# One encoder layer on one core: new tile order in the projection, one score plane, key remainders and the low gate plane on GpSimd

## The chip, the cores and the metric

One Trainium2 chip; the program runs on one of its cores. A core has TensorE (PE, matrix products; PEld is its weight load), VectorE (DVE), ScalarE (ACT), GpSimd (POOL), SyncE (SP) and 16 DMA engines. The metric is the device time of one execution, in microseconds (us).

## The reference

One encoder layer over 1024 + 256 tokens of width 1024: a token mixer (gated linear attention in two directions, and a Fourier branch, merged by gates), layer norm, a channel mixer that picks 16 of 16384 experts for each of 8 heads and token, layer norm. Cut to what the change touches:

```python
h = x @ w_in                                  # q, k, v, r, af, ab, f in one projection
o_fwd = gla_one_direction(q, k, v, log_af, strict=False)
o_bwd = rev(gla_one_direction(rev(q), rev(k), rev(v), rev(log_ab), strict=True))
...
scores = jnp.where(mask, scores, 0.0)         # lower triangle, or strictly upper in the other direction
o_intra = jnp.einsum('bhncs,bhnsv->bhncv', scores, vc)
...
o = rms_norm(o_fwd + o_bwd) * silu(r);  fr = jnp.real(jnp.fft.fft2(fg, axes=(1, 3)))
...
qh = (xb @ w_pq).reshape(t, PEER_HEADS, 2, PEER_QDIM // 2)
s = jnp.einsum('thpc,hpkc->thpk', qh, peer_keys)
s_top, i_top = lax.top_k(s, PEER_TOPK)        # 16 best keys in each half
...                                           # 16 best pairs: idx (expert), g (softmax gate)
a = gelu(einsum('td,ted->te', xb, peer_u[idx]));  out = einsum('te,ted->td', g * a, peer_v[idx])
```

## The kernel before

The kernel runs nine stages one behind the other, each a function with its own streams of instructions for the engines, and a barrier of all engines after each (`R.release`): `project`, `gated_attention`, `fourier`, `merge`, `mix_norm`, `best_keys`, `best_pairs`, `dense_gates`, `experts`. Order inside a stage is written out by hand with semaphores. A product in full precision is three products of f16 halves (`hi_lo`, L126 to L128), so most operands are split: ACT writes the high half, DVE the remainder.

**project.** After v come 13 tiles of 128 columns (`tile(n)`, n = 0 to 12; 24 products for each of three blocks of 512, 512 and 256 tokens). In order they are the gate ranks (0), q and k (1 to 4, kept in `R.proj`), r (5 to 8) and f (9 to 12); r and f leave through `p_leaving` to `rf_scratch`. ACT empties a tile's blocks (`evacuate`, L247) and makes the high half of the weights of tile n + 2 (`w_split`, L236), DVE the low half (L306); PE waits for it before tile n + 2.

**Ahead.** Beside this three streams prepare the experts' second table: `peer_v` is 128 planes of 128 x 1024. For each plane ("unit") POOL issues a load into a ring of four buffers (L87), ACT writes the high half (`high`, L95), DVE the low half (`low`, L100), POOL issues the store to `v_scratch` (L105). `project` handles `V_EARLY` = 56 units (8 before the tiles, then four for each tile, placed between the blocks' evacuations), `merge` the other 72. At its end POOL waits for its last stores.

**gated_attention.** The masked scores of the two directions are two planes of `a_probs` (first index `dr`); `masked` copies them under a mask into zeroed planes (L560), `out` multiplies v with each plane (L690, L692) and adds the states' part (L695).

**fourier.** For each of four groups: `fold`, `channels`, and `time` with three blocks of tokens (n = 0 to 11 in all): ACT scales a block (L811) and makes its high half (L814), DVE its low half (L843).

**best_keys.** For m = 0 to 15: PE projects (`project_half`), ACT copies out and makes the high half (L1245), DVE the remainder (`queries`, L1293), PE scores, DVE finds the 16 best (`top`).

**dense_gates.** Gates of 768 tokens become a dense 128 x 128 table for each token, as a product of two one-hot operands. For each group of eight tokens ("octet", 96 in all) DVE does four f16 operations of 128 x 1024, all with two tensors in SBUF: `hot_i` (L1762, is_equal), `hot_j` (L1765, is_equal), and `hot_g`, `hot_i` times the high (L1768) and the low (L1769) part of the gate; then it waits for its own last one. PE does 16 products per octet (L1784, L1785), ACT empties PSUM (L1798), SP stores. Elsewhere POOL multiplies or adds only at L1636 and L1939; it issues its DMAs and copies indices (L1929) in `experts`.

Of the kernel before, what the change touches and what calls it, by code (L numbers as in the profile page):

```python
# [69 lines left out]
V_EARLY = EXPERTS // P - KO * V_TILE  # L70


class Ahead:
# [33 lines left out]
    def moves(self, pool, A, count):  # L107
# [4 lines left out]
        with pool.Fori(0, turns) as i:  # L112
            for r in range(lot):
                self.store(pool, lot * i + r, r % self.slots)
                self.load(pool, A, lot * i + (r + ring), r % ring)
# [4 lines left out]
        for o in range(self.slots):  # L120
            pool.wait_ge(self.v_out[o], 16 * (count // self.slots))
# [15 lines left out]
def project(nc, A, R):  # L137


    with ExitStack() as c:  # L140
        sb = lambda n, s, d: c.enter_context(nc.sbuf_tensor(n, s, d))
        sem = R.semaphore
        N_TILES, FIRST_OUT = NM + 1 + HEADS + GROUPS, NM + 1
# [21 lines left out]
        START, HEAD, EACH = 8, 12, 4  # L165
# [5 lines left out]
        assert HEAD + EACH * (N_TILES - 2) >= V_EARLY  # L171
# [14 lines left out]
        def _(sp):  # L186
# [24 lines left out]
            for n in range(2, N_TILES):  # L211
                load(NV + n, n % 2, A["w_proj"][n])
                if n - 3 >= FIRST_OUT:
                    store(n - 3)
            for n in range(N_TILES - 3, N_TILES):
                store(n)
            sp.wait_ge(stored, 32)
            for r in range(3):
                sp.wait_ge(left_out[r], 16 * len([n for n in range(FIRST_OUT, N_TILES) if n % 3 == r]))

        @block.scalar
        def _(act):
# [57 lines left out]
            for n in range(1, N_TILES):  # L280
                evacuate(n)
                if n + 2 < N_TILES:
                    w_split(n + 2)
                if n <= 4:
                    soft_part(n - 1)

        @block.vector
        def _(dve):
# [39 lines left out]
            for n in range(1, N_TILES):  # L328
                if n + 2 < N_TILES:
                    w_split(n + 2)  # L330
                for r in units_of(n):
# [73 lines left out]
def gated_attention(nc, A, R):  # L405
# [3 lines left out]
    with ExitStack() as c:  # L409
# [10 lines left out]
        probs = sb("a_probs", [P, 2, 2, TT, P], f32)  # L420
# [112 lines left out]

        @block.vector
        def _(dve):
# [61 lines left out]
            sums(0)  # L597
            sums(1)
            dve.memset(eps[:], RMS_EPS)
            dve.memset(ones[:], 1.0).then_inc(made, 1)  # L600
            dve.memset(probs[:, 0].rearrange("p b c d -> p (b c d)"), 0.0)
            gated(0)
            dve.memset(probs[:, 1].rearrange("p b c d -> p (b c d)"), 0.0)
            for dr in range(2):
                for n in FIRST[dr]:
                    last = dve.memset(state[:, dr, n], 0.0)
            last.then_inc(made, 1)
            dve.wait_ge(made, 2)
            gated(1)
            dve.wait_ge(consts_in, 48)  # L610
# [26 lines left out]
        def _(pe):  # L637
# [43 lines left out]
            def out(n_h):  # L681
# [17 lines left out]
            def mean_square(n_h):  # L699
                pe.wait_ge(made, 2)  # L700
# [25 lines left out]
def fourier(nc, A, R):  # L726


    with ExitStack() as c:
# [25 lines left out]
        def in_order(fold, channels, time):  # L755
# [4 lines left out]
            for g in range(GROUPS):  # L760
# [20 lines left out]
        def _(act):  # L781
# [22 lines left out]
            def time(g):  # L804
                act.wait_ge(first_ok, g + 1)
                for b, (t0, n_t, *_) in enumerate(BANKS):
# [7 lines left out]
                    act.activation(R.f_hi[:, g, t0:t0 + n_t], out[:, n % 2, 0:n_t], ACT.Copy).then_inc(t_hi, 1)  # L814
            in_order(fold, channels, time)

        @block.vector
        def _(dve):
# [20 lines left out]
            def time(g):  # L839
                for b, (t0, n_t, *_) in enumerate(BANKS):  # L840
# [3 lines left out]
                                      ALU.subtract).then_inc(t_lo, 1)  # L844
            in_order(fold, channels, time)
# [40 lines left out]
def merge(nc, A, R):  # L886


    with ExitStack() as c:
# [16 lines left out]
        ahead = Ahead(nc, c, R, "m", V_EARLY, 3, 2)  # L906
# [280 lines left out]
def best_keys(nc, A, R):  # L1187


    with ExitStack() as c:  # L1190
# [89 lines left out]
        def _(dve):  # L1280
# [47 lines left out]
            with dve.Fori(1, HP // 2 - 1) as i:  # L1328
                queries(2 * i, 0)
# [3 lines left out]
                queries(2 * i + 1, 1)  # L1333
# [363 lines left out]
def dense_gates(nc, A, R):  # L1697
# [3 lines left out]
    with ExitStack() as c:  # L1701
# [7 lines left out]
        hot_i, hot_j = sb("g_hot_i", [P, PAIRED, OCT, TWICE], f16), sb("g_hot_j", [P, RING, NKEYS, OCT], f16)  # L1709
# [3 lines left out]
        iota_ok, i_ok, hot_ok, mm, ev = [sem("g_" + n) for n in "iota_ok i_ok hot_ok mm ev".split()]  # L1713
# [34 lines left out]
        def _(dve):  # L1748
# [7 lines left out]
            def body(n, turn, first):  # L1756
                for o in range(NO):
# [4 lines left out]
                    dve.tensor_tensor(flat(hot_i[:]), flat(iota_2[:]), each(R.i[:, toks]), ALU.is_equal).then_inc(i_ok, 1)  # L1762
# [5 lines left out]
                    dve.tensor_tensor(flat(hot_g[:, s, 0]), flat(hot_i[:]), each(R.g_hi[:, toks]), ALU.mult)  # L1768
# [587 lines left out]
```

## Time and profile before

| | |
|---|---|
| three runs | 4059.6, 4067.83, 4070.2 us; median 4067.83 |
| profiled execution | 4064.85 us; span from first to last instruction 4062.9 us |
| PE busy | 3559.1 us (88%) |
| DVE busy | 3023.8 us (74%) |
| ACT busy | 1499.4 us (37%) |
| POOL busy | 833.7 us (21%) |

The span is that of one profiled execution. Busy time counts an engine's instructions, overlaps among them once; it says nothing of what a stage waits for, which is read from the rows below. PEclk is TensorE's granted clock as a share of 2.4 GHz, so 0.50 is the 1.2 GHz level.

### The profile page before, as it was taken

The numbers are of one execution on the slowest core, as the hardware profiler recorded it, in microseconds if no ns is written. First come the engines' busy times: TensorE is split into PE (matmuls) and PEld (weight loads), VectorE is DVE, ScalarE is ACT, GpSimd is POOL, SyncE is SP. The second block draws the span as 40 slices with busy tenths as digits, with TensorE's granted clock in tenths as the row PEclk, the third lists the DMA queues.
The fourth block names the chain that finished last, engine by engine and source line by source line (L and its number), as shares of the span: only waits on it lengthen the run. The fifth ranks groups of instructions, "written<-read, shape, count | busy, mean of one in ns | idle before, by whom it ended". The sixth has DMA issues, their size and how long they took to land.

```text
span 4062.9 us, 59209 instructions
## 1 busy us (share of the span) xinstructions
PE 3559.1 (88%) x19642; PEld 1999.3 (49%) x19642; DVE 3023.8 (74%) x5597; ACT 1499.4 (37%) x2650; POOL 833.7 (21%) x920
## 2 busy tenths in 40 slices
PE   7876878997989568676799999999999999999995
PEld 3435754553445334565354554545455454545543
DVE  3336222554669979897788988888888888889888
ACT  3632133443333244343333433333333333333332
POOL 1120000221000001000233332333323333323333
PEclk9885668998989889555899999999999999999998
DMA  7572014877111010567888989889998989999895
GB/s 278 210 261 90 13 72 187 289 262 246 52 52 41 18 60 1 155 197 217 308 338 346 364 340 364 340 342 348 345 355 335 366 343 348 353 342 364 337 352 186
DMA packets 284840, 996.95 MB, mean 245 GB/s; under 512 B 21008, under 2 KB 124240, under 8 KB 217552
## 3 DMA queue, kind: packets, MB, share of 16 engines
q0 software_dynamic: 110592, 671.14, 44.2%
q1 hardware_dynamic: 174160, 324.66, 22.1%
q8 instruction: 53, 0.87, 0.1%
q14 instruction: 35, 0.29, 0.0%
HBM read 860.45 MB, written 135.27 MB: 245 GB/s over the span
## 4 chain that ended last, share of the span: by engine, by line
PE 20%; DMA 13%; DVE 12%; issue 5%; ACT 1%; DVEq 0%; POOLq 0%; POOL 0%; SPq 0%; ACTq 0%
DMA x_rows<-in_peer_uv,x_index 13%; DVE acc L2036 6%; PE x_ps_a L2177 4%; PE x_ps_a L2172 4%; PE x_ps_a L2173 4%; PE x_ps_v L126 3%; PE x_ps_v L127 3%; PE x_ps_v L128 3%; DVE x_rows L2060 3%; DVE acc L2042 1%; DVE x_w L2073 1%; DVE x_w_lo L2079 1%; DMA x_gate_st<-gate_scratch 1%; ACT x_w L1979 0%; ACT x_w_hi L1985 0%
## 5 line engine op out<-in xcount | busy, mean ns | idle before, releaser
L1931 POOL DMA_INDIRECT x_rows<-in_peer_uv,x_index x512 | 581.0, 1135 | 1074.6 <-DVE acc L2036 938.0
L126 PE MATMUL x_ps_v<-x_v,x_w_hi 128*128 128x512 f16 x1536 | 587.8, 383 | 78.7 <-DVE acc L2042 78.2
L2036 DVE SCALAR_TENSOR_TENSOR acc<-x_rows,x_share,acc 128x1024 f32<-128x1024 f32 x512 | 655.8, 1281 | 0.0
L2172 PE MATMUL x_ps_a<-h_hi,x_u_hi 128*128 128x256 f16 (+1 forms) x2048 | 622.6, 327 | 21.4 <-ACT x_u_hi L1947 15.6
L2173 PE MATMUL x_ps_a<-h_lo,x_u_hi 128*128 128x256 f16 (+1 forms) x2048 | 622.4, 327 | 0.0
L127 PE MATMUL x_ps_v<-x_v,x_w_hi 128*128 128x512 f16 x1536 | 587.5, 383 | 0.0
L128 PE MATMUL x_ps_v<-x_v,x_w_lo 128*128 128x512 f16 x1536 | 586.9, 382 | 0.0
L1967 ACT ACTIVATE x_dots<-x_dots 128x1 f32<-128x1 f32 x512 | 103.8, 203 | 980.4 <-DVE x_dots L2060 980.4
L2060 DVE CUSTOM_DVE_ANT_0 x_rows<-h_lo,x_rows 128x1024 f32<-128x1024 f32 x256 | 312.6, 1221 | 89.4 <-DMA x_rows<-in_peer_uv,x_index 88.9
L2177 PE MATMUL x_ps_a<-h_hi,x_u_lo 128*128 128x256 f16 (+1 forms) x2048 | 375.0, 326 | 0.0
L2060 DVE CUSTOM_DVE_ANT_0 x_rows<-h_hi,x_rows 128x1024 f32<-128x1024 f32 x256 | 312.5, 1221 | 24.0 <-DMA x_rows<-in_peer_uv,x_index 22.9
L126 PEld LDWEIGHTS x_ps_v<-x_v,x_w_hi 128*128 128x128 f16 x1536 | 151.3, 99 | 272.5 <-DVE acc L2042 94.4
L2172 PEld LDWEIGHTS x_ps_a<-h_hi,x_u_hi 128*128 128x128 f16 x2048 | 201.3, 98 | 159.7 <-ACT x_u_hi L1947 15.8
L2173 PEld LDWEIGHTS x_ps_a<-h_lo,x_u_hi 128*128 128x128 f16 x2048 | 201.3, 98 | 137.0 <-issue 1.5
L2177 PEld LDWEIGHTS x_ps_a<-h_hi,x_u_lo 128*128 128x128 f16 x2048 | 200.6, 98 | 132.7
L1784 PE MATMUL g_ps<-g_hot_g,g_hot_j 128*128 128x128 f16 x768 | 195.0, 306 | 60.7 <-DVE g_hot_g L1769 60.7
L128 PEld LDWEIGHTS x_ps_v<-x_v,x_w_lo 128*128 128x128 f16 x1536 | 151.4, 99 | 184.7 <-issue 6.0
L2073 DVE TENSOR_TENSOR x_w<-x_w,x_gate 128x512 f32<-128x512 f32 (+1 forms) x256 | 142.1, 555 | 130.6 <-ACT x_w L1979 129.4
L127 PEld LDWEIGHTS x_ps_v<-x_v,x_w_hi 128*128 128x128 f16 x1536 | 151.3, 99 | 176.8 <-issue 5.2
L2042 DVE SCALAR_TENSOR_TENSOR acc<-x_ps_v,acc 128x1024 f32<-128x1024 f32 x192 | 233.9, 1218 | 0.0
L1956 ACT ACTIVATE x_gate<-x_gate_st 128x1024 f32<-128x1024 f32 x96 | 199.9, 2082 | 8.0 <-DMA x_gate_st<-gate_scratch 5.0
L1929 POOL COPY x_index<-expert 128x4 uint32 (+1 forms) x128 | 68.8, 537 | 640.4 <-DVE acc L2036 364.1
(333 smaller groups left out, 6636.8 us busy)
## 6 DMA issues: line engine op xcount, KB each, us to landing
x_u_st<-in_peer_u_t SPq DMA_DIRECT2D x128, 512.0 KB, 7.0
x_v<-v_scratch SPq DMA_DIRECT2D x128, 512.0 KB, 8.8
gate_scratch<-g_out SPq DMA_DIRECT2D x24, 2048.0 KB, 8.7
x_gate_st<-gate_scratch SPq DMA_DIRECT2D x96, 512.0 KB, 6.6
m_v_st<-in_peer_v POOLq DMA_DIRECT2D x72, 512.0 KB, 5.6
v_scratch<-m_v_out POOLq DMA_DIRECT2D x72, 512.0 KB, 4.3
p_v_st<-in_peer_v POOLq DMA_DIRECT2D x56, 512.0 KB, 7.8
v_scratch<-p_v_out POOLq DMA_DIRECT2D x56, 512.0 KB, 6.9
```

Source lines behind the costliest of these rows:

```text
L126: pe.matmul(out, lhs_hi, rhs_hi, start=first, stop=False)
L127: pe.matmul(out, lhs_hi, rhs_lo, start=False, stop=False)
L128: return pe.matmul(out, lhs_lo, rhs_hi, start=False, stop=last)
L1784: pe.matmul(ps[:, q % 4, u], hot_j[:, s, :, t], hot_g[:, s, 0, :, t], start=True, stop=False)
L1931: pool.indirect_dma_start(rows[:, m % RING], None, uv_all, bass.IndirectOffsetOnAxis(ap=index[:, tile % 2, m % PER_TILE:m % PER_TILE + 1], ...
L1956: act.activation(gate[:, :, t0:t0 + PIECE], gate_st[:].rearrange("p t e -> p e t"), ACT.Copy).then_inc(gate_ok, 1)
L2036: dve.scalar_tensor_tensor(R.acc[:, DT + tile], rows[:, r, D:2 * D], share[:, s:s + 1], R.acc[:, DT + tile], ALU.mult, ALU.add).then_inc(v ...
L2042: dve.scalar_tensor_tensor(R.acc[:, t], ps_v[:, slot], 1 / (VSCALE * GSCALE), R.acc[:, t], ALU.mult, ALU.add).then_inc(added, 1)
L2060: dve.tensor_tensor_reduce(out=rows[:, k % RING, 0:D].rearrange("p (k c) -> p k c", k=KO), in0=h_rows(R, tile), in1=rows[:, k % RING, 0:D] ...
L2172: pe.matmul(out, u_hi[:, e, ko], R.h_hi[:, ko, t], start=ko == 0, stop=False)
L2173: pe.matmul(out, u_hi[:, e, ko], R.h_lo[:, ko, t], start=False, stop=False)
L2177: last = pe.matmul(out, u_lo[:, e, ko], R.h_hi[:, ko, t], start=False, stop=ko == KO - 1)
```

## The change

Six edits:

1. **project**: the tiles come in the order gate ranks, r, f, q, k, so the leaving tiles are 1 to 8. `w_split(n + 2)` stands directly behind tile n's evacuation, three of the tile's four units come after it, and the fourth behind the first block of the next tile.
2. **Ahead**: `project` handles 46 units (2 at tile 0, four for each of tiles 1 to 9, none at tiles 10 to 12); 10 units move into `fourier`, one behind each of the last ten blocks, through a ring of four buffers and two output slots; POOL starts them when the stage's last table has landed. `merge` keeps 72.
3. **gated_attention**: one plane of `a_probs` for each head; both directions' masked scores are copied into it (the masks do not overlap), and `out` multiplies v with it once. The memsets go from DVE to POOL.
4. **best_keys**: `queries` goes from DVE to POOL.
5. **dense_gates**: POOL multiplies `hot_i` by the low gate parts; `hot_i` has two buffers, and DVE may be at most two octets ahead of POOL (`low_ok`).
6. DVE's wait for its own `hot_ok` at the end of each octet is gone.

```diff
@@ project
             def evacuate(n):
...
                 for b, (t0, n_t) in enumerate(BLOCKS):
                     act.wait_ge(m_mm, NB * n + b + 1)
                     act.activation(dst[:, t0:t0 + n_t], ps[:, n % 2, b, 0:n_t], func, scale=1 / WSCALE).then_inc(m_ev, 1)
-                    for r in units[len(units) * b // NB:len(units) * (b + 1) // NB]:
-                        ahead.high(act, 0, 1, r)
+                    if n > 1 and b == 0:
+                        for r in units_of(n - 1)[EACH - 1:]:
+                            ahead.high(act, 0, 1, r)
+                if n + 2 < N_TILES and n:
+                    w_split(n + 2)
+                for r in units if n == 0 else units[:EACH - 1]:
+                    ahead.high(act, 0, 1, r)
@@ gated_attention
-                    pe.matmul(dst[:, t], v, probs[:, 0, h, n], start=True, stop=False)
                     more = [(dr, ch) for ch in (2 * n, 2 * n + 1) for dr in range(2) if ch not in FIRST[dr]]
-                    last = pe.matmul(dst[:, t], v, probs[:, 1, h, n], start=False, stop=not more)
+                    last = pe.matmul(dst[:, t], v, probs[:, h, n], start=True, stop=not more)
@@ fourier
+        @block.gpsimd
+        def _(pool):
+            pool.wait_ge(time_in[KF], 16)
+            ahead.moves(pool, A, V_MIDDLE)
...
                     act.activation(R.f_hi[:, g, t0:t0 + n_t], out[:, n % 2, 0:n_t], ACT.Copy).then_inc(t_hi, 1)
+                    if n in UNIT:
+                        ahead.high(act, 0, 1, UNIT[n])
@@ best_keys
+        @block.gpsimd
+        def _(pool):
+            def queries(m, s):
+                pool.wait_ge(q_hi_ok, m + 1)
+                pool.tensor_tensor(q_lo[:, s], q[:, s], q_hi[:, s], ALU.subtract).then_inc(q_lo_ok, 1)
@@ dense_gates, DVE
-                    dve.tensor_tensor(flat(hot_i[:]), flat(iota_2[:]), each(R.i[:, toks]), ALU.is_equal).then_inc(i_ok, 1)
+                    if not first or o >= 2:
+                        dve.wait_ge(low_ok, NO * n + o - 1)
+                    dve.tensor_tensor(flat(hot_i[:, o % 2]), flat(iota_2[:]), each(R.i[:, toks]), ALU.is_equal
+                                      ).then_inc(i_ok, 1)
...
-                    dve.tensor_tensor(flat(hot_g[:, s, 1]), flat(hot_i[:]), each(R.g_lo[:, toks]), ALU.mult).then_inc(hot_ok, 1)
-                    dve.wait_ge(hot_ok, NO * n + o + 1)
@@ dense_gates, POOL
+                    if not first or o >= RING:
+                        pool.wait_ge(mm, 2 * (NO * n + o - RING + 1))
+                    pool.wait_ge(i_ok, NO * n + o + 1)
+                    pool.tensor_tensor(flat(hot_g[:, s, 1]), flat(hot_i[:, o % 2]), each(R.g_lo[:, toks]), ALU.mult
+                                       ).then_inc(low_ok, 1)
```

On ACT, in `project` between two weight splits (L236; L247 empties a block, L95 is a unit's high half), before:

```order
L236 ACTIVATE p_w_hi<-p_w_st 128x1024
L247 ACTIVATE p_leaving<-p_ps 128x512
L95 ACTIVATE p_v_out<-p_v_st 128x1024
L247 ACTIVATE p_leaving<-p_ps 128x512
L95 ACTIVATE p_v_out<-p_v_st 128x1024
L247 ACTIVATE p_leaving<-p_ps 128x256
L95 ACTIVATE p_v_out<-p_v_st 128x1024 x2
```

The same place in the change (a unit's high half is L96 there):

```order
L236 ACTIVATE p_w_hi<-p_w_st 128x1024
L96 ACTIVATE p_v_out<-p_v_st 128x1024 x3
L247 ACTIVATE p_leaving<-p_ps 128x512
L96 ACTIVATE p_v_out<-p_v_st 128x1024
L247 ACTIVATE p_leaving<-p_ps 128x512
L247 ACTIVATE p_leaving<-p_ps 128x256
```

Between a tile's last evacuation and the next weight split stood two units; now nothing stands there.

On DVE in `dense_gates`, one octet and the first of the next, before:

```order
L1762 TENSOR_TENSOR g_hot_i<-g_iota,i 128x1024
L1765 TENSOR_TENSOR g_hot_j<-g_iota,j 128x1024
L1768 TENSOR_TENSOR g_hot_g<-g_hot_i,g_hi 128x1024
L1769 TENSOR_TENSOR g_hot_g<-g_hot_i,g_lo 128x1024
L1762 TENSOR_TENSOR g_hot_i<-g_iota,i 128x1024
```

In the change, the same place on DVE:

```order
L1782 TENSOR_TENSOR g_hot_i<-g_iota,i 128x1024
L1786 TENSOR_TENSOR g_hot_j<-g_iota,j 128x1024
L1789 TENSOR_TENSOR g_hot_g<-g_hot_i,g_hi 128x1024
L1782 TENSOR_TENSOR g_hot_i<-g_iota,i 128x1024
L1786 TENSOR_TENSOR g_hot_j<-g_iota,j 128x1024
```

And POOL, from the end of `best_pairs` into the stage (it had no instruction here before but the barrier's):

```order
L1406 UNCONDITIONAL_BRANCH
L406 ISA
L1793 UNCONDITIONAL_BRANCH
L1804 TENSOR_TENSOR g_hot_g<-g_hot_i,g_lo 128x1024 x8
L1744 UNCONDITIONAL_BRANCH
L1744 ISA
```

The fourth operation of each octet has moved from DVE's row to POOL's; its inputs are still written and read in SBUF.

## Rows read from the trace of the kernel before

**Rows 1.** Stretches: us, busy us (count) by engine, PEclk, DMA share, GB/s.
```profile
1.00:336.40 335.40, 260.16 (x1200) 125.50 (x1200) 115.59 (x91) 140.61 (x163) 59.98 (x112) 0.88 0.68 249
571.00:644.40 73.40, 55.21 (x348) 31.21 (x348) 28.20 (x60) 26.76 (x60) 0.00 (x0) 0.86 0.27 99
644.40:996.00 351.60, 317.19 (x1728) 170.28 (x1728) 165.89 (x177) 134.16 (x154) 76.87 (x144) 0.95 0.77 266
1135.00:1418.50 283.50, 239.81 (x1632) 141.49 (x1632) 242.97 (x1360) 82.83 (x112) 0.00 (x0) 0.92 0.11 34
1640.00:1915.50 275.50, 206.25 (x1536) 180.58 (x1536) 241.62 (x393) 115.28 (x192) 0.00 (x0) 0.50 0.67 191
```

**Rows 2.** Costliest groups in 1640 to 1915.5: busy us, mean ns, idle before.
```profile
L1784 PE MATMUL g_ps<-g_hot_g,g_hot_j 128*128 128x128 f16 x768 | 195.0, 306 | 60.7 <-DVE g_hot_g L1769 60.7
...
L1769 DVE TENSOR_TENSOR g_hot_g<-g_hot_i,g_lo 128x1024 f16<-128x1024 f16 x96 | 65.7, 685 | 0.0
```

**Rows 3.** DVE in order of time, one octet: start us, duration us, [idle before].
```profile
1703.40 0.69 DVE L1762 TENSOR_TENSOR g_hot_i<-g_iota,i 128x1024 f16<-128x1024 f16 x1 [0.15 <-DVE g_hot_g L1769]
1704.02 0.68 DVE L1765 TENSOR_TENSOR g_hot_j<-g_iota,j 128x1024 f16<-128x1024 f16 x1
...
1706.06 0.69 DVE L1762 TENSOR_TENSOR g_hot_i<-g_iota,i 128x1024 f16<-128x1024 f16 x1 [0.15 <-DVE g_hot_g L1769]
```

**Rows 4.** POOL in order of time, near the end of experts.
```profile
4050.88 2.34 POOL L1939 TENSOR_TENSOR acc<-acc,x_v 128x1024 f32<-128x1024 f32 x1 [1.23 <-DVE acc L2144]
```

**Rows 5.** DVE in order of time, the same place.
```profile
4049.59 1.21 DVE L2144 TENSOR_TENSOR acc<-acc,x_v 128x1024 f32<-128x1024 f32 x1
4050.97 3.33 DVE L2144 TENSOR_TENSOR acc<-acc,x_v 128x1024 f32<-128x1024 f32 x1 [0.17 <-ACT acc L2028]
```

**Rows 6.** Line L1929: duration in ns, min/median/max, first and last start.
```profile
L1929 POOL COPY x_index<-expert x128: 185/186/1245, 1915.7 to 3992.5; 128x4 uint32 x124, 128x4 uint32<-128x4 uint32 x4
```

**Rows 7.** POOL in order of time, one of the long copies.
```profile
2617.05 1.23 POOL L1929 COPY x_index<-expert 128x4 uint32 x1 [0.60 <-DVE acc L2036]
```

**Rows 8.** DVE in order of time, the same place.
```profile
2617.00 1.22 DVE L2060 CUSTOM_DVE_ANT_0 x_rows<-h_hi,x_rows 128x1024 f32<-128x1024 f32 x1 [0.17 <-DMA x_rows<-in_peer_uv,x_index]
```

**Rows 9.** Waits in 163 to 318.5: us in total, times, longest.
```profile
ACT p_v_out L95 <- DMA p_v_st<-in_peer_v: 90.8, 34, 9.1
...
PE p_ps L126 <- DVE p_w_lo L306: 35.2, 8, 5.4
```

**Rows 10.** PE in order of time, in a stretch of project at full clock.
```profile
150.06 0.38 PE L126 MATMUL p_ps<-p_x_hi,p_w_hi 128*128 128x512 f16 x1
...
150.71 0.38 PE L126 MATMUL p_ps<-p_x_hi,p_w_hi 128*128 128x512 f16 x1
```

**Rows 11.** One stretch of project with waits, columns as in Rows 1.
```profile
240.00:260.00 20.00, 15.63 (x76) 7.74 (x75) 5.77 (x5) 6.88 (x9) 4.27 (x8) 0.83 0.79 290
```

**Rows 12.** DMA in 160 to 320: GB/s in 40 equal slices.
```profile
GB/s 378 5 185 251 421 325 0 278 287 421 356 6 277 274 417 376 55 249 352 420 271 130 227 404 420 169 228 238 422 421 35 148 317 415 335 1 172 333 422 420
```

**Rows 13.** POOL in order of time: the last issue in project.
```profile
320.63 0.53 POOL L105 DMA_DIRECT2D v_scratch<-p_v_out  x1 [1.92 <-DVE p_v_out L100]
```

**Rows 14.** POOL in order of time: the last issue in merge.
```profile
989.51 0.53 POOL L105 DMA_DIRECT2D v_scratch<-m_v_out  x1 [2.07 <-DVE m_v_out L100]
```

**Rows 15.** PE in order of time, start of the products of a_probs.
```profile
388.63 0.77 PE L690 MATMUL a_ps_a<-a_probs,v 128*128 128x128 f32 x2 [2.69 <-issue]
389.19 0.63 PE L692 MATMUL a_ps_a<-a_probs,v 128*128 128x128 f32 x2
389.75 0.47 PE L695 MATMUL a_ps_a<-a_q_in,a_state 64*128 64x64 f32 x1
```

**Rows 16.** ACT in order of time, its last operation in fourier.
```profile
642.93 0.42 ACT L814 ACTIVATE f_hi<-f_out 128x256 f16<-128x256 f32 x1
```

**Rows 17.** PE in order of time, its last long wait in best_keys.
```profile
1392.33 0.29 PE L126 MATMUL k_ps_s<-k_k_hi,k_q_hi 128*128 128x128 f16 x1 [12.48 <-DVE k_q_lo L1293]
```

**Rows 18.** Line L1293: duration in ns, min/median/max.
```profile
L1293 DVE TENSOR_TENSOR k_q_lo<-k_q,k_q_hi x16: 1483/1488/1494, 1159.3 to 1390.8; 128x1280 f16<-128x1280 f32 x16
```

More of the change, by code:

```diff
@@ L111, in moves @@
         turns = (count - ring) // lot
[L112 to L115, printed above, removed]
+        if turns:
+            with pool.Fori(0, turns) as i:
+                for r in range(lot):
+                    self.store(pool, lot * i + r, r % self.slots)
+                    self.load(pool, A, lot * i + (r + ring), r % ring)
         for n in range(lot * turns, count):
@@ L328, in _ @@
             for n in range(1, N_TILES):
+                if n > 1:
+                    for r in units_of(n - 1)[EACH - 1:]:
+                        ahead.low(dve, 0, 1, r)
                 if n + 2 < N_TILES:
                     w_split(n + 2)
-                for r in units_of(n):
+                for r in units_of(n)[:EACH - 1]:
                     ahead.low(dve, 0, 1, r)
@@ L532, in _ @@
                 high(2 * pr + 1)
+        @block.gpsimd
+        def _(pool):
+            pool.memset(eps[:], RMS_EPS)
+            pool.memset(ones[:], 1.0)
+            for dr in range(2):
+                for n in FIRST[dr]:
+                    pool.memset(state[:, dr, n], 0.0)
+            pool.memset(probs[:].rearrange("p b c d -> p (b c d)"), 0.0).then_inc(made, 1)
         @block.vector
@@ L597, in _ @@
             sums(0)
+            gated(0)
             sums(1)
[L599 to L608, printed above, removed]
             gated(1)
+            dve.wait_ge(made, 1)
             dve.wait_ge(consts_in, 48)
@@ L765, in in_order @@
                 time(g)
+        ahead = Ahead(nc, c, R, "f", V_EARLY, 4, 2)
+        UNIT = {n: n - (NB * GROUPS - V_MIDDLE) for n in range(NB * GROUPS - V_MIDDLE, NB * GROUPS)}
         block = c.enter_context(nc.Block())
+        @block.gpsimd
+        def _(pool):
+            pool.wait_ge(time_in[KF], 16)
+            ahead.moves(pool, A, V_MIDDLE)
         @block.sync
@@ L844, in time @@
                                       ALU.subtract).then_inc(t_lo, 1)
+                    if n in UNIT:
+                        ahead.low(dve, 0, 1, UNIT[n])
             in_order(fold, channels, time)
@@ L1712, in dense_gates @@
         ps = c.enter_context(nc.psum_tensor("g_ps", [P, 4, QUAD, NKEYS], f32))
-        iota_ok, i_ok, hot_ok, mm, ev = [sem("g_" + n) for n in "iota_ok i_ok hot_ok mm ev".split()]
+        iota_ok, i_ok, low_ok, hot_ok, mm, ev = [sem("g_" + n) for n in "iota_ok i_ok low_ok hot_ok mm ev".split()]
         stored = [sem("g_stored0"), sem("g_stored1")]
@@ L1767, in body, with _ @@
                     dve.wait_ge(i_ok, NO * n + o + 1)
-                    dve.tensor_tensor(flat(hot_g[:, s, 0]), flat(hot_i[:]), each(R.g_hi[:, toks]), ALU.mult)
-                    dve.tensor_tensor(flat(hot_g[:, s, 1]), flat(hot_i[:]), each(R.g_lo[:, toks]), ALU.mult).then_inc(hot_ok, 1)
-                    dve.wait_ge(hot_ok, NO * n + o + 1)
+                    dve.tensor_tensor(flat(hot_g[:, s, 0]), flat(hot_i[:, o % 2]), each(R.g_hi[:, toks]), ALU.mult
+                                      ).then_inc(hot_ok, 1)
             bodies(dve, body)
+        @block.gpsimd
+        def _(pool):
+            def body(n, turn, first):
+                for o in range(NO):
+                    s = (NO * turn + o) % RING
+                    toks = bass.ds(BODY * n + OCT * o, OCT)
+                    each = lambda ap: ap.rearrange("p (a t) c -> p a (t c)", a=1).to_broadcast([P, PAIRED, OCT * TWICE])
+                    flat = lambda ap: ap.rearrange("p n t c -> p n (t c)")
+                    if not first or o >= RING:
[3 more added lines that the diff above has]
+                                       ).then_inc(low_ok, 1)
+            bodies(pool, body)
         @block.tensor
```

58 lines of the change are left out of this document (27 added, 31 removed).

## The prediction

> **What bounds the kernel now.** I read the stretches of the stages first, then inside each touched stage the groups and waits, then the instructions in order of time. In the stretches [rows 1] the reader is to see PE's busy time against the stretch. `project` keeps PE busy for 260 of 335 us: 75 us without a product. `merge` is nearly full (317 of 352). In `best_keys` DVE is the fullest (243 of 283.5). In `dense_gates` DVE is busy 241.6 of 275.5 us, while PE has 206 us of work at a granted clock of 0.50, the lower of its two levels; PE's idle time there is one wait, 60.7 us for the last of DVE's four operations [rows 2]. An octet of DVE takes from 1703.40 to 1706.06, 2.66 us, with 0.15 us of idle for its own semaphore [rows 3]; 96 of them make 255 us of the 275.5. So DVE sets this stage, and POOL, which does nothing there, looks like free room. The rest (2130 us of `experts` among it) isn't touched.
>
> The sum is made against the profiled execution, 4064.85 us with a span of 4062.9, which lies 3 us below the median of the runs. A measurement of this kernel tells a change from none beyond about 0.3%, 12 us.
>
> **Dense gates: +153 us (bounds −15 and +198).** Removed from DVE: one operation of four per octet (685 ns busy [rows 2], 0.62 us from start to start [rows 3]) and the idle 0.15. Three remain: about 1.9 us per octet. Added on POOL: 96 multiplies of 128x1024. The trace has no f16 one on POOL; the nearest row is its f32 addition of the same shape, 2.34 us [rows 4]. If the two engines worked beside each other, POOL would set the octet at 2.34 plus some 0.15 for a semaphore, 2.5 against 2.66: 96 times −0.16 is the lower bound, −15 us.
>
> But they don't seem to. While POOL's addition ran from 4050.88 to 4053.22, DVE's of the same shape, 1.21 us when alone, began at 4050.97 and took 3.33 us: it ended at 4054.30, 1.08 after POOL did [rows 5]. It ran, in effect, behind POOL's. The other way round, POOL's copies of 128x4, 0.185 us at the median, go up to 1.245 [rows 6], and one that began at 2617.05 ended at 2618.28 [rows 7], with the DVE operation that had begun at 2617.00 and ended at 2618.22 [rows 8]. In both cases DVE's operation had two tensors in SBUF and POOL's read SBUF. The Trainium skill, "SBUF — State Buffer", section "SBUF: two separate sides", says that whichever of a DVE operation with two SBUF inputs and a GpSimd operation that reads SBUF starts first holds a shared pair of ports for the whole instruction, while the other is fully blocked; these rows agree, with 3.33 against 1.21 us.
>
> All three operations left on DVE have two tensors in SBUF, and so has POOL's. Then an octet is their sum, whichever begins: 2.34 + 3 × 0.62 + some 0.05 for a handoff = 4.25 us against 2.655, times 96 = **+153**. The second buffer of `hot_i` doesn't help: it lets the engines be in different octets, not at work together. The upper bound takes DVE's operations unpipelined, and two semaphores: 2.34 + 3 × 0.69 + 2 × 0.15 = 4.7, +198. PE needs about 206/96 = 2.1 us per octet at its lower level and ends up waiting longer, for `low_ok` of POOL; ACT's and SP's work per octet is unchanged and spread wider. I take the serial case, because the rows show the exclusion in both directions.
>
> **Project: −58 us (−40 to −63).** Now ACT may stand 90.8 us in this stretch waiting for a unit's load while the next weight split is queued behind it, and PE waits eight times, 35.2 us in all, for the low half of weights that DVE makes afterwards [rows 9]. After the change the split stands directly behind the tile's last evacuation, and the units, with their waits for loads, come after it. PE then has a whole tile's products ahead of it while the split is made. I count 33 of the 35.2 as gone. Where PE isn't interrupted, three products of 512 columns take 0.65 us [rows 10], so a tile takes 8 × (0.65 + 0.65 + 0.33) = 13.0 us; where the waits come its granted clock is 0.83 [rows 11]. The 15.6 us of products in such 20 us would be 13.0 at full clock; that 2.6 us over the four or five such stretches in which the eight waits lie is some 11 us more. Last, the tail: POOL's last issue is at 320.63 [rows 13], the stage ends at 336.4, 15.8 us later, of which PE works little. The units now end three tiles, 39 us, before PE does, so this tail becomes one of ordinary evacuation: −14. The limit is the traffic: four loads, four stores and a tile's own weights and result are some 5 MB per tile, 12.3 us at the 420 GB/s that the best slices show [rows 12], against 13.0. That is close: if the loads lag, ACT's evacuations behind a unit are late again, PE finds no free PSUM, and half of the waits and of the clock's share stay: −40. Ten units fewer are moved here.
>
> **Fourier: +15 us (+8 to +22).** It gets those ten units. ACT's high half is 1.0 us (an estimate: four times the columns of the 0.42 us operation [rows 16], less its fixed part), DVE's low half 1.2, like the row of the same shape [rows 5]. PE has idle time here (55 busy of 73 [rows 1]), so most hides behind PE's blocks; where a channel's evacuation stands behind them PE waits, some 4 us in all. At the end ACT's last block operation is over at 643.35 [rows 16] and the stage ends at 644.4. Now a high, a low and a store follow, then POOL's wait for it. Such ends took 15.8 us from the last issue in `project` [rows 13] and 6.5 in `merge` [rows 14]. 2.2 + 6.5 to 15.8 − 1 is 8 to 17 us; with the 4, 8 to 21. I take 15. `merge` keeps 72 units and its end: 0.
>
> **Attention: −18 us (−17 to −23).** The products with the second plane go: ten blocks of tokens for four heads, 40 products in full f32, two instructions each, in a stretch where PE goes from one to the next. From the start of the first plane's pair to that of the second's is 0.56 us, and as long again to what follows [rows 15]; where pairs follow without a stall I take 0.45 as an estimate, the 0.47 us of one instruction. 40 × 0.45 to 0.56 = 18 to 22. The masked copies are as many as before. The memsets that move to POOL lie beside DVE's sums before the first mask; I count nothing, and if POOL were late by one, 2 us.
>
> **Best keys: −10 us (−13 to +2).** DVE loses 16 operations of 1.49 us [rows 18], 24 us of its 243. PE is the other long one (240 of 283.5), so not all of this comes back; what does is the wait of 12.48 us before the last scores, where PE stood for `k_q_lo` behind DVE's longer work [rows 17]. POOL's subtraction of 1280 columns takes 2.34 × 1280/1024 = 2.9 us, so some 10 of those 12.5 go. It also excludes DVE's weight remainders for up to 2.9 us per m, 16 times; these have slack, as DVE works ahead of PE, but not if DVE is the bound: that is the +2.
>
> **Sum.** −58 − 18 + 15 − 10 + 153 = +82: 4065 + 82 = 4147 for the profiled execution, and with the 3 us to the median **4150 us**.
>
> **Rivals.** (A) *The two engines do work together in f16.* The rows of exclusion are of f32 and of a custom operation. An f16 DVE operation here does 1024 columns in 0.62 us, twice the rate of the f32 one's 1.21, so it runs in another mode, and might take the ports otherwise. Then `dense_gates` gives −15 and the total is −86: about 3982, faster. A page bears on it: the Trainium skill, "Advanced Engine Details and Errata", section "VectorE Performance Modes", lists a double rate for 16-bit data with one read port, and says that GpSimd and the modes with two ports block each other. By that this rival would hold; but the f32 operation of rows 5, at single rate, was blocked all the same. I give 0.07. (B) *POOL's f16 multiply is much shorter than the f32 addition.* The total breaks even where dense gates costs +71, an octet of 3.4 us, POOL's multiply at 1.5. At half of 2.34, 1.2, the octet is 3.1, +43 us and the total 4040, faster. Nothing in the trace speaks for POOL being faster in f16; 0.06. (C) *Project gives half of what I count*, since traffic at 5 MB a tile leaves no room: the sum is +100, 4170; 0.2, in the range. (D) *Handoffs are dear*, or DVE's three operations are each stopped once: 4.7 us per octet, 4195; 0.15, and beyond 4210 0.05. (E) *POOL's multiply is somewhat shorter*, 1.8 to 2.1 us: 3.7 to 4.0 per octet, 4100 to 4130; 0.15. The forecast's own case, 4130 to 4170, holds 0.32.
>
> **How the numbers follow.** The range 4090 to 4210 leaves out A, B and what is beyond D, some 0.18. Faster by over 0.3% is A with most of B, 0.12; within 0.3% 0.02; slower 0.86.
>
> **What would show it.** Right: `dense_gates` 420 to 440 us long, octets of 4.2 to 4.4 us; DVE operations there with durations of some 2.3 us or more where POOL's began first, and POOL's stretched where DVE's did; PE waiting for POOL's line. `project` 275 to 285 us, without waits for `p_w_lo`; its clock above 0.9; `fourier` some 85 to 90 us with an idle end; PE's 12 us wait in `best_keys` gone. Wrong: DVE's f16 operations at 0.69 us inside POOL's spans (A), or POOL's at half of 2.34 us (B); waits for loads that moved from the splits to PE's PSUM in `project` (C).

## The result and the profile after

The change made the kernel slightly slower: 4085.2 us median of 11 runs (4074.2 to 4091.3) against 4061.9 of before (4054.3 to 4070.2); the ratio is 1.005, with an interval of 1.0038 to 1.0063. The direction was forecast; the size was not: 4150 us were predicted with a range from 4090, and the measured +23 us are a little over a quarter of the +82 of the sum. The profiled execution has a span of 4079.9 us, 17.0 above that of before.

The stretches of the stages after, columns as in [rows 1]; in this order `project` and 90 us inside it, `gated_attention`, `fourier`, `merge`, `best_keys`, `dense_gates`:

```profile
1.00:267.10 266.10, 243.45 (x1200) 122.47 (x1200) 104.67 (x81) 134.91 (x157) 49.13 (x92) 0.94 0.72 275
160.00:250.00 90.00, 90.00 (x500) 48.64 (x498) 46.65 (x36) 51.47 (x62) 24.46 (x46) 1.00 0.94 371
267.10:488.80 221.70, 175.39 (x880) 147.44 (x880) 89.05 (x116) 60.76 (x49) 2.98 (x7) 0.54 0.04 13
488.80:576.20 87.40, 57.30 (x348) 31.92 (x348) 40.11 (x70) 36.21 (x70) 10.55 (x20) 0.81 0.56 203
576.50:927.40 350.90, 316.14 (x1728) 170.03 (x1728) 165.87 (x177) 133.94 (x154) 76.58 (x144) 0.95 0.77 266
1065.90:1337.70 271.80, 237.51 (x1632) 140.22 (x1632) 231.57 (x1344) 82.41 (x112) 41.91 (x16) 0.94 0.11 35
1558.20:1934.90 376.70, 206.25 (x1536) 180.61 (x1536) 361.06 (x297) 115.00 (x192) 231.47 (x96) 0.50 0.49 139
```

Against [rows 1]: `project` 335.4 to 266.1, −69; attention −13 (234.6 us from 336.4 to 571.0 before); `fourier` 73.4 to 87.4, +14; `merge` −1; `best_keys` 283.5 to 271.8, −12; `dense_gates` 275.5 to 376.7, +101. Their sum is +20.6; the untouched stages give the other −3.6. So the stage that was forecast to lose did lose, by 101 us where the sum had 153, and the rest gave a little more than expected.

DVE in order of time in `dense_gates`, one octet and the first of the next (columns as in [rows 3]):

```profile
1701.72 0.68 DVE L1782 TENSOR_TENSOR g_hot_i<-g_iota,i 128x1024 f16<-128x1024 f16 x1
1702.33 0.68 DVE L1786 TENSOR_TENSOR g_hot_j<-g_iota,j 128x1024 f16<-128x1024 f16 x1
1702.93 2.62 DVE L1789 TENSOR_TENSOR g_hot_g<-g_hot_i,g_hi 128x1024 f16<-128x1024 f16 x1
1705.47 0.68 DVE L1782 TENSOR_TENSOR g_hot_i<-g_iota,i 128x1024 f16<-128x1024 f16 x1
```

POOL in order of time, the same place:

```profile
1702.59 2.41 POOL L1804 TENSOR_TENSOR g_hot_g<-g_hot_i,g_lo 128x1024 f16<-128x1024 f16 x1 [1.34 <-DVE g_hot_i L1782]
1706.34 2.40 POOL L1804 TENSOR_TENSOR g_hot_g<-g_hot_i,g_lo 128x1024 f16<-128x1024 f16 x1 [1.34 <-DVE g_hot_i L1782]
```

The octet is 3.75 us (1701.72 to 1705.47), 2.66 before [rows 3]. The exclusion shows in f16 as well: the high multiply, 0.69 us where POOL does nothing in the stage (first experiment), takes 2.62 and ends at 1705.55, 0.55 after POOL's multiply (1705.00). POOL's idle 1.34 us are the time in which DVE finishes that multiply and makes the next `hot_i`. What PE waited for in this stage (us in total, times, longest):

```profile
PE g_ps L1820 <- DVE g_hot_g L1789: 162.1, 96, 10.8
```

### The profile page after: what moved, and what is told of

Read it like the earlier page. It is cut to its first block, busy times and chain, and to the rows that moved or that the text cites. A ratio compares the mean times of both kernels' runs of the same rounds, so it can differ in the third digit from the quotient of the medians.

```text
span 4079.9 us, 59347 instructions
## 1 busy us (share of the span) xinstructions
PE 3521.0 (86%) x19562; PEld 1982.0 (49%) x19562; DVE 3129.2 (77%) x5477; ACT 1501.1 (37%) x2654; POOL 1112.5 (27%) x1039
## 4 chain that ended last, share of the span: by engine, by line
PE 21%; DMA 13%; DVE 12%; issue 5%; ACT 1%; DVEq 0%; POOLq 0%; POOL 0%; SPq 0%; ACTq 0%
DMA x_rows<-in_peer_uv,x_index 12%; DVE acc L2072 6%; PE x_ps_a L2213 4%; PE x_ps_a L2209 4%; PE x_ps_a L2208 4%; PE x_ps_v L128 3%; PE x_ps_v L129 3%; PE x_ps_v L130 3%; DVE x_rows L2096 3%; DVE acc L2078 1%; DVE x_w L2109 1%; DVE x_w_lo L2115 1%; DMA x_gate_st<-gate_scratch 1%; ACT x_w L2015 0%; DVE x_stats L2165 0%
## 5 line engine op out<-in xcount | busy, mean ns | idle before, releaser
L2208 PE MATMUL x_ps_a<-h_hi,x_u_hi 128*128 128x256 f16 (+1 forms) x2048 | 621.4, 327 | 23.2 <-ACT x_u_hi L1983 16.4
L1804 POOL TENSOR_TENSOR g_hot_g<-g_hot_i,g_lo 128x1024 f16<-128x1024 f16 x96 | 231.5, 2411 | 133.2 <-DVE g_hot_i L1782 133.2
L1789 DVE TENSOR_TENSOR g_hot_g<-g_hot_i,g_hi 128x1024 f16<-128x1024 f16 x96 | 251.1, 2615 | 0.0
```

Source lines behind the costliest of these rows:

```text
L1789: dve.tensor_tensor(flat(hot_g[:, s, 0]), flat(hot_i[:, o % 2]), each(R.g_hi[:, toks]), ALU.mult).then_inc(hot_ok, 1)
L1804: pool.tensor_tensor(flat(hot_g[:, s, 1]), flat(hot_i[:, o % 2]), each(R.g_lo[:, toks]), ALU.mult).then_inc(low_ok, 1)
L2208: pe.matmul(out, u_hi[:, e, ko], R.h_hi[:, ko, t], start=ko == 0, stop=False)
```

## The experiments

**Low multiply back on VectorE**, everything else as changed.

```diff
@@ dense_gates, DVE
                     dve.tensor_tensor(flat(hot_g[:, s, 0]), flat(hot_i[:, o % 2]), each(R.g_hi[:, toks]), ALU.mult
                                       ).then_inc(hot_ok, 1)
+                    dve.tensor_tensor(flat(hot_g[:, s, 1]), flat(hot_i[:, o % 2]), each(R.g_lo[:, toks]), ALU.mult
+                                      ).then_inc(low_ok, 1)
@@ dense_gates, POOL (its whole block goes)
...
-                    pool.tensor_tensor(flat(hot_g[:, s, 1]), flat(hot_i[:, o % 2]), each(R.g_lo[:, toks]), ALU.mult
-                                       ).then_inc(low_ok, 1)
```

> The changed kernel with the low multiply back on VectorE, behind the high one, still without the wait at the octet's end. Theory (POOL's multiply costs DVE its own time): the octet falls from 3.75 to four operations of 0.62, 2.5 us, dense_gates from 377 to some 262, the whole to some 3970 us. Rival (the stage was not longer because of POOL, but because of the two buffers and the added waits on low_ok, which stay here): the octet stays above 3 us and the whole above 4030. If only the dropped wait gives nothing: octet 2.66, dense_gates 275, 3984 us.

Measured 3947.1 us, ratio to before 0.9715 (0.9687 to 0.9743): the fastest kernel here that does the whole work. Its stretches of `gated_attention` and `dense_gates`:

```profile
266.20:477.00 210.80, 161.51 (x880) 134.79 (x880) 88.45 (x116) 60.77 (x49) 2.98 (x7) 0.60 0.04 14
1549.80:1799.00 249.20, 204.68 (x1536) 180.87 (x1536) 233.14 (x393) 115.57 (x192) 0.00 (x0) 0.68 0.74 211
```

DVE in order of time:

```profile
1699.90 0.69 DVE L1782 TENSOR_TENSOR g_hot_i<-g_iota,i 128x1024 f16<-128x1024 f16 x1
...
1701.71 0.69 DVE L1791 TENSOR_TENSOR g_hot_g<-g_hot_i,g_lo 128x1024 f16<-128x1024 f16 x1
1702.31 0.70 DVE L1782 TENSOR_TENSOR g_hot_i<-g_iota,i 128x1024 f16<-128x1024 f16 x1
```

The octet is 2.41 us, four starts 0.60 apart, so POOL's work costs the stage 127 us, and the rival (buffers and waits are to blame) falls. Against [rows 3] the octet is also 0.25 shorter: the wait at its end had cost not only the idle 0.15 but the overlap of one operation with the next. This stage is 26 us shorter than before. The whole lies 23 us under the expected 3970: the stage came out 13 us under its 262, and `gated_attention`, in which nothing was edited, took 210.8 us at a clock of 0.60 against 221.7 at 0.54 in the profile of the change.

**Dense gates alone changed**: the kernel before, with the whole function `dense_gates` of the change; its core:

```diff
@@ dense_gates, DVE
-                    dve.tensor_tensor(flat(hot_g[:, s, 1]), flat(hot_i[:]), each(R.g_lo[:, toks]), ALU.mult).then_inc(hot_ok, 1)
-                    dve.wait_ge(hot_ok, NO * n + o + 1)
...
@@ dense_gates, POOL
...
+                    pool.tensor_tensor(flat(hot_g[:, s, 1]), flat(hot_i[:, o % 2]), each(R.g_lo[:, toks]), ALU.mult
+                                       ).then_inc(low_ok, 1)
```

> The kernel before with dense_gates alone as in the change. Theory (the stages add up): the stage 377 us as in the change, the whole 4062 + 101 = 4163 us. Rival (the stage is longer since the earlier stages end sooner, through clock or traffic): a stage nearer to 275 and the whole below 4110. By the prediction's own term, +153, it would be 4215.

Measured 4166.8 us, ratio 1.0247 (1.0218 to 1.0276), +100 us. The stretches of attention (unchanged here) and `dense_gates`:

```profile
337.70:567.20 229.50, 178.78 (x960) 151.77 (x960) 93.13 (x124) 60.66 (x49) 0.00 (x0) 0.59 0.04 13
1634.70:2011.20 376.50, 206.23 (x1536) 180.54 (x1536) 361.10 (x297) 115.10 (x192) 231.62 (x96) 0.50 0.49 140
```

The stage is 376.5 us as in the change: its cost doesn't hang on the other edits.

**Another order on DVE**: the comparison `hot_j` behind the high multiply.

```diff
@@ dense_gates, DVE
                     dve.wait_ge(i_ok, NO * n + o + 1)
+                    dve.tensor_tensor(flat(hot_g[:, s, 0]), flat(hot_i[:, o % 2]), each(R.g_hi[:, toks]), ALU.mult)
                     dve.tensor_tensor(hot_j[:, s], iota[:], R.j[:, toks].rearrange("p (a t) -> p a t", a=1).to_broadcast(
-                        [P, NKEYS, OCT]), ALU.is_equal)
-                    dve.tensor_tensor(flat(hot_g[:, s, 0]), flat(hot_i[:, o % 2]), each(R.g_hi[:, toks]), ALU.mult
-                                      ).then_inc(hot_ok, 1)
+                        [P, NKEYS, OCT]), ALU.is_equal).then_inc(hot_ok, 1)
```

> The changed kernel with DVE's comparison hot_j moved behind the high multiply, so that the multiply is the operation in progress when POOL's begins, and the comparison the one that comes after. Theory 1 (whatever DVE operation with two tensors in SBUF has begun goes on while POOL's starts up, and the next one is held to POOL's end): the comparison now takes 2.6 us and the multiply 0.68, the octet stays 3.75 us, the whole within 10 us of 4085. Theory 2 (comparisons run beside POOL, only multiplies are held): the comparison takes 0.68 us beside POOL, the octet falls to 2.5 to 3.1 us, the whole to 3965 to 4025.

Measured 4094.0 us (one run). DVE in order of time:

```profile
1700.99 0.68 DVE L1782 TENSOR_TENSOR g_hot_i<-g_iota,i 128x1024 f16<-128x1024 f16 x1
1701.79 0.69 DVE L1787 TENSOR_TENSOR g_hot_g<-g_hot_i,g_hi 128x1024 f16<-128x1024 f16 x1
1702.40 2.62 DVE L1788 TENSOR_TENSOR g_hot_j<-g_iota,j 128x1024 f16<-128x1024 f16 x1
1704.94 0.68 DVE L1782 TENSOR_TENSOR g_hot_i<-g_iota,i 128x1024 f16<-128x1024 f16 x1
```

POOL in order of time, the same place:

```profile
1701.86 2.61 POOL L1803 TENSOR_TENSOR g_hot_g<-g_hot_i,g_lo 128x1024 f16<-128x1024 f16 x1 [1.33 <-DVE g_hot_i L1782]
```

Now the comparison takes 2.62 us and the multiply 0.69: which DVE operation is held depends on its place, not on its kind, and theory 2 falls. The octet is 3.95 where theory 1 had 3.75, since the multiply has to wait for `hot_i` (starts 0.80 apart instead of 0.60), so POOL begins earlier against the operation in progress; its multiply took 2.61 there, having begun 0.07 us behind DVE's.

**POOL apart**: DVE waits for POOL's multiply before `hot_j`.

```diff
@@ dense_gates, DVE
+                    dve.wait_ge(low_ok, NO * n + o + 1)
                     dve.tensor_tensor(hot_j[:, s], iota[:], R.j[:, toks].rearrange("p (a t) -> p a t", a=1).to_broadcast(
```

> The changed kernel with a wait on DVE for POOL's multiply of the same octet before hot_j, so that POOL's runs with DVE at rest. Theory 1 (POOL's 2.41 us are its own, and some 0.4 us of them go by before it keeps DVE out): POOL's multiply still takes 2.35 to 2.45 us; the octet is 0.86 + 2.41 + 0.1 + 2 x 0.6 = 4.6 us, the whole some 4165. Theory 3 (POOL was itself held for the rest of DVE's comparison, some 0.35 us): POOL's multiply takes 2.05 us, the octet 4.2, the whole some 4130.

Measured 4132.9 us (one run). POOL in order of time:

```profile
1701.05 2.13 POOL L1805 TENSOR_TENSOR g_hot_g<-g_hot_i,g_lo 128x1024 f16<-128x1024 f16 x1 [2.20 <-DVE g_hot_i L1782]
1705.38 2.13 POOL L1805 TENSOR_TENSOR g_hot_g<-g_hot_i,g_lo 128x1024 f16<-128x1024 f16 x1 [2.20 <-DVE g_hot_i L1782]
```

POOL's multiply alone is 2.13 us and the octet 4.33 (1701.05 to 1705.38). So theory 3 holds, with 2.13 and 4.33 for its 2.05 and 4.2: in the change POOL is itself held, for 2.41 − 2.13 = 0.28 us, by the comparison in progress; theory 1 had the 2.41 as POOL's own. Both engines hold each other.

**Half of the low multiply** on POOL (512 columns), the other half on DVE.

```diff
@@ dense_gates, DVE, behind the high multiply
...
+                    dve.tensor_tensor(flat(hot_g[:, s, 1, PAIRED // 2:PAIRED]), flat(hot_i[:, o % 2, PAIRED // 2:PAIRED]), eh(R.g_lo[:, toks]), ALU.mult).then_inc(hot_ok, 1)
@@ dense_gates, POOL, in place of the whole multiply
...
+                    pool.tensor_tensor(flat(hot_g[:, s, 1, 0:PAIRED // 2]), flat(hot_i[:, o % 2, 0:PAIRED // 2]), eh(R.g_lo[:, toks]), ALU.mult).then_inc(low_ok, 1)
```

> The changed kernel with the low multiply halved: POOL does the first 512 of 1024 columns, VectorE the others in an operation of its own behind the high multiply. Theory (one after the other, POOL's price proportional to its columns): POOL alone 2.13 us for 1024, so 1.07 to 1.2 for 512; the octet 3.75 - 1.0 + 0.33 = 3.05 to 3.15, the whole some 4020 to 4030. Rival (the loss is a fixed cost of each exchange between the engines): the octet stays above 3.4 and the whole above 4055. If the engines worked side by side it would be 2.2 us and 3940.

Measured 4023.4 us (one run). DVE in order of time:

```profile
1700.12 0.68 DVE L1782 TENSOR_TENSOR g_hot_i<-g_iota,i 128x1024 f16<-128x1024 f16 x1
...
1701.32 1.65 DVE L1789 TENSOR_TENSOR g_hot_g<-g_hot_i,g_hi 128x1024 f16<-128x1024 f16 x1
1702.90 0.41 DVE L1791 TENSOR_TENSOR g_hot_g<-g_hot_i,g_lo 128x512 f16<-128x512 f16 x1
1703.23 0.68 DVE L1782 TENSOR_TENSOR g_hot_i<-g_iota,i 128x1024 f16<-128x1024 f16 x1
```

The octet is 3.11 us, inside what the serial account gave beforehand: the loss goes with POOL's time. With 0, 512 and 1024 columns on POOL the octet is 2.41, 3.11 and 3.75 us, so neither of the two shares tried is worth giving away.

**POOL writes without reading.** The low part is left out: POOL does a tiny operation that carries the wait, and two fills.

```diff
@@ dense_gates, POOL
...
-                    pool.tensor_tensor(flat(hot_g[:, s, 1]), flat(hot_i[:, o % 2]), each(R.g_lo[:, toks]), ALU.mult
-                                       ).then_inc(low_ok, 1)
+                    pool.tensor_tensor(tiny[:, o % 2], hot_i[:, o % 2, 0, 0], hot_i[:, o % 2, 0, 0], ALU.mult)
+                    pool.memset(spare[:, o % 2], 0.0)
+                    pool.memset(flat(hot_g[:, s, 1]), 0.0).then_inc(low_ok, 1)
```

> The changed kernel with POOL's multiply replaced by one tiny operation (128x2, it carries the wait) and two fills with zero of 128x1024 f16, which write SBUF and read none of it; the low gate part is left out of the result. A fill of 128x2560 f32 took 2.22 us in the changed kernel, so two of these are estimated at some 1.8 us. Theory 1 (POOL keeps DVE out while it reads SBUF): DVE's high multiply takes 0.69 us beside the fills, the octet is set by POOL or DVE at 1.9 to 2.4 us, the whole 3910 to 3955. Rival (any POOL operation on SBUF keeps DVE out): the multiply takes over 1.8 us, the octet is 3.4 to 3.8, the whole 4050 to 4090.

Measured 3921.7 us (one run). The stretch of `dense_gates`:

```profile
1557.80:1765.40 207.60, 188.53 (x1536) 187.99 (x1536) 183.60 (x297) 112.96 (x192) 186.95 (x288) 0.95 0.91 253
```

DVE in order of time:

```profile
1701.38 0.69 DVE L1787 TENSOR_TENSOR g_hot_j<-g_iota,j 128x1024 f16<-128x1024 f16 x1
1701.98 0.69 DVE L1790 TENSOR_TENSOR g_hot_g<-g_hot_i,g_hi 128x1024 f16<-128x1024 f16 x1
1702.71 0.69 DVE L1783 TENSOR_TENSOR g_hot_i<-g_iota,i 128x1024 f16<-128x1024 f16 x1
```

POOL in order of time, the same place:

```profile
1700.72 0.95 POOL L1806 MEMSET g_spare<- 128x1024 f16 x1
1701.61 0.95 POOL L1807 MEMSET g_hot_g<- 128x1024 f16 x1
1702.52 0.19 POOL L1805 TENSOR_TENSOR g_tiny<-g_hot_i 128x2 f16<-128x2 f16 x1
```

POOL's operations follow each other without a gap here, and DVE's three keep their 0.69 us. So it isn't POOL's work as such that keeps DVE out, nor its writes, but an operation that reads SBUF. That is the condition in the Trainium skill, "SBUF — State Buffer", section "SBUF: two separate sides"; the runs agree on both sides of it (2.62 with reads, 0.69 without). Where it has the other operation fully blocked for the whole instruction, the runs differ a little: some 0.13 us at either edge run side by side (next section).

**Units back in project**, on the kernel with the low multiply on DVE: `fourier` handles none, tiles 10 to 12 of the new order 4, 4 and 2.

```diff
-V_MIDDLE = 10
+V_MIDDLE = 0
...
@@ fourier
-            pool.wait_ge(time_in[KF], 16)
-            ahead.moves(pool, A, V_MIDDLE)
```

> The kernel with the low multiply on VectorE (3947 us) and the ten units of fourier back in project, at tiles 10 to 12 of the new order (4, 4 and 2). Theory (a unit costs its tail only at a stage's end): fourier falls from 91 to some 73 us, project gets a tail of some 13 us at its end, from 265 to 278, the whole 3940 to 3945. Rival 1 (traffic: the units of the last tiles come late and hold back the last evacuations): project 285 or more, the whole above 3950. Rival 2 (project hides them wholly, as PE ends after them): project 267, the whole 3930.

Measured 4014.7 us, ratio to before 0.9885 (0.9863 to 0.9907): 68 us more than with the units in `fourier`. The stretches of `project`, `fourier` and `experts`:

```profile
1.00:282.60 281.60, 243.28 (x1200) 122.43 (x1200) 116.87 (x91) 144.90 (x167) 59.79 (x112) 0.92 0.77 297
498.70:573.00 74.30, 56.43 (x348) 31.53 (x348) 28.19 (x60) 26.75 (x60) 0.00 (x0) 0.87 0.27 98
1804.00:4009.40 2205.40, 2036.10 (x10752) 1059.02 (x10752) 1871.17 (x2438) 799.19 (x1782) 700.37 (x650) 0.97 0.87 330
```

The same three in the kernel with the low multiply on DVE:

```profile
1.00:266.20 265.20, 243.44 (x1200) 122.48 (x1200) 104.65 (x81) 134.90 (x157) 49.30 (x92) 0.94 0.72 276
477.00:567.80 90.80, 60.26 (x348) 33.37 (x348) 40.24 (x70) 36.30 (x70) 10.60 (x20) 0.80 0.54 196
1799.00:3939.00 2140.00, 2011.96 (x10752) 1052.55 (x10752) 1869.71 (x2438) 803.17 (x1782) 669.50 (x650) 0.98 0.89 340
```

For the question asked, the answer is in the first two rows: `fourier` is 16.5 us shorter than its 90.8, `project` 16.4 longer than its 265.2, near the theory's 73 and 278. Moving the units gains nothing; they pay a tail at the end of either stage. The whole lies above rival 1's 3950, but not for its reason: `project` stays under its 285. The loss is in `experts`, 2205 us instead of 2140, in which nothing was edited. From the page of the profile, the two instruction queues (packets, MB, share):

```profile
q8 instruction: 52, 0.85, 0.1%
q14 instruction: 105, 0.86, 0.1%
```

The second had 35 packets in every other kernel up to here. ACT waited before `x_gate` in `experts` for nothing that the profile shows: 79.4 us in 15 places, where the kernel with the low multiply on DVE has 3.1 us in 15.

**Two waits more**: two waits on a semaphore that is already past, in ACT's row of `fourier`, in the kernel with the low multiply on DVE.

```diff
@@ fourier, ACT, time
+                    if n >= NB * GROUPS - 2:
+                        act.wait_ge(t_ev, n)
```

> The kernel with the low multiply on VectorE (3947 us) and two more waits in ScalarE's row of fourier, both on a semaphore that is already past, which cost nothing there and move all later code of ScalarE by two instructions. Units back in project had moved it by as many, and its experts took 2205 us instead of 2140, with 15 stalls of some 5 us before x_gate and 105 instead of 35 packets in one instruction queue. Theory (the place of ScalarE's loop in its code makes it load instructions anew): experts 2200, the 15 stalls, 105 packets, the whole some 4010. Rival (the units' new place caused it, by memory or traffic): experts 2140, no stalls, the whole 3947.

Measured 4019.4 us (two runs), ratio to before 0.987 (0.981 to 0.994). The stretch of `experts`:

```profile
1808.00:4027.20 2219.20, 2041.24 (x10752) 1059.95 (x10752) 1872.08 (x2438) 800.98 (x1782) 694.82 (x650) 0.96 0.86 328
```

The costliest groups of ACT there:

```profile
L1980 ACT ACTIVATE x_gate<-x_gate_st 128x1024 f32<-128x1024 f32 x96 | 198.7, 2069 | 86.5 <-issue 80.4 <-DMA x_gate_st<-gate_scratch 6.0
```

The instruction queue again had 105 packets. So the 65 to 80 us are not the units': they come with a change of one or two instructions in ACT's row ahead of `experts`. The expectation counted two in both kernels. The traces count 5806 instructions of ACT with the units back and 5805 with the two waits, against 5804 with the low multiply on DVE, so by this count the two runs don't share one shift. (The attention of this run was also some 10 us longer, at a granted clock that varies from run to run.)

## Why the prediction was wrong

The wrong step is the size of one term, **dense gates +153**, in the line "2.34 + 3 × 0.62 + some 0.05 for a handoff = 4.25". Its mechanism was right: the engines work one after the other, in f16 too, in both directions, and the rivals' octets of 2.5 (A) and 3.1 us (B) didn't come. The octet was 3.75, 0.50 less, which is 48 of the 52 us by which the stage's +101 missed. The runs give each part. POOL's multiply alone is 2.13 us, not the 2.34 of the f32 addition in [rows 4]: −0.21. DVE's operations follow at 0.60: −0.06. And the exchange costs nothing but gains 0.18: the two engines overlap at their edges. At the front POOL lost 0.28 of the 0.42 us that the comparison still ran (it had begun 0.26 earlier and takes 0.68); at the back DVE lost 2.62 − 0.68 = 1.94 of the 2.07 us that POOL still ran (from 1702.93 to 1705.00). That is 0.14 and 0.13 us of overlap, of which 0.08, by which DVE's own operations overlap (0.68 long, 0.60 apart), is already in the 0.60; what is left, 0.19, is the 0.18 but for rounding. The split between the edges rests on POOL's recorded spans; 3.75 and 0.60 are steps between DVE's starts. I had priced the edges as handoffs by an end-to-start sum; the rows of [rows 5] already had it: 3.33 against 1.21 is 2.12 us lost of the 2.25 that POOL ran on, 0.13 of overlap.

With 3.75 the same sum gives +34 and 4102, inside the range. The stages of both signs nearly cancel, so an error of a third in the largest term moved the total by more than twice what was left. That the direction came right hung on a remainder of 17 us in the profiled execution, so it says little for the sum. Nor do the 5 us by which 4085.2 lies below the range: the median of before itself came out 5.9 us lower in eleven runs than in the three that the sum started from.

Of the rivals E came nearest: the octet lies in its 3.7 to 4.0. But it put all of this down to a POOL multiply of 1.8 to 2.1 us, and of the 0.50 us POOL's 2.13 explains 0.21. C, called half of what project was said to give, was priced at −40, which is more than half of −58; it didn't come.

The other terms:

- **Project, −58 said, −69 measured**, outside its range on the good side. The mechanism is as described: in 160 to 250 PE is busy 90.0 of 90.0 us at clock 1.00, so rival C (traffic) didn't come, with 371 GB/s moved. PE's idle time fell by 53 us, of which the tail is 17; the other 36 are the waits, for 33 said. PE's busy time fell from 260.2 to 243.5 with the same 1200 products, so the clock (0.88 before, 0.94 after) gave 17, not 11. The tail gave 17, not 14: the last product's start was 18 us ahead of the stage's end (318.07 to 336.4), and is 1.4 now (265.69 to 267.1).
- **Attention, −18 said, −13 in this profile.** The clock was 0.54 in this run. At the same clock, 0.56, the stage is 234.6 us before and 216.1 with the units back in project: −18.5, as costed.
- **Fourier, +15 said, +14 measured.** POOL's last issue at 570.85 stands 5.4 us ahead of the end.
- **Best keys, −10 said, −12 measured.** PE's wait of 12.48 us [rows 17] is gone: it waited 2.8 us in all for POOL's remainders, which take 2.62 us, for 2.9 said. The feared +2 did exist in part: two weight remainders of 16 were held to 2.8 us, and DVE's copies too (below). PE's wait (us, times, longest) and the weight remainders (ns, min/median/max):

```profile
PE k_ps_s L128 <- POOL k_q_lo L1355: 2.8, 1, 2.8
L1300 DVE SCALAR_TENSOR_TENSOR k_w_lo<-k_w_st,k_w_hi x16: 1209/1212/2797, 1071.3 to 1281.9; 128x1024 f16<-128x1024 f32 x16
```

Of what should show it: DVE's multiply was stretched above 2.3 us and POOL's held as well; `dense_gates` is 377 us long, under the stated 420, and `project` 266, under the stated 275. PE's wait was put down to DVE's high multiply (162 us), not to POOL's line, since the held multiply ends after POOL's.

## What to carry to other kernels

An idle GpSimd isn't free room for work that reads SBUF beside a VectorE that works on pairs of SBUF tensors: its operation takes nearly its own time out of VectorE's, here 3.75 − 3 × 0.60 = 1.95 us for a multiply that VectorE does in 0.60, so moving one lost at both sizes tried. Before moving, ask whether VectorE waits there; in `best_keys`, where POOL's subtraction ran mostly beside operations that it didn't hold, the same move gained 12 us (PE's wait for the remainders fell from 14.4 to 2.8). When terms of both signs are large, measure the largest in its own row: the whole version without it, 3947 us, was 2.9% faster than before.

## What was not expected of the hardware

- A DVE copy with one tensor in SBUF is held too. In `best_keys` after, the copies of the 16 best (128x160 f32):

```profile
L1328 DVE COPY top_v<-k_val x16: 243/716/1953, 1119.4 to 1336.7; 128x160 f32 x12, 128x160 f32<-128x160 f32 x4
```

  Minimum, median and maximum in ns; before they were 243/244/245. One began at 1207.80 and ended at 1208.51, POOL's subtraction at 1208.41. In all, 14 of the 16 copies ran beside a subtraction, and all of these were held. The only searches that ran beside it, FIND_INDEX8, kept their 0.28 to 0.29 us; MAX8 and MATCH_REPLACE8 never met it.
- POOL's multiply in f16 is 2.13 us where its f32 addition of the same shape is 2.34; a fill of that size is 0.95.
- One or two more instructions in ScalarE's row cost 65 to 80 us in a stage that, with the two waits, begins 1200 us later: 15 stalls of some 5.3 us at one place of its loop, with 70 more packets in an instruction queue. That the loop then has to be loaded anew each turn fits both runs but isn't shown; which place in the code is safe wasn't tried.
- In `dense_gates` PE's granted clock was 0.50 in the change, 0.68 with the low multiply on DVE and 0.95 with the fills. PE was without work for 170, 45 and 19 us of the stage there: where the other engines held PE up less, its clock was higher. Before, with 69 us, it was 0.50 too.
